# VectorE finishes kv, q and the rotary keys one projection task later in the scan stage of a hybrid attention and mLSTM layer

**Trace summary.** The page is one execution under the profiler, slowest core; times in us unless marked ns, Lnnn a source line. Parts: engine busy times, 40 slices in busy tenths (PEclk is TensorE's granted clock), DMA queues, the critical chain, the costliest instruction groups (busy, mean ns, idle before and its releaser), DMA issues.

```text
span 700.6 us, 12750 instructions; the slowest of 8 cores (692.2 to 700.6 us)
## 1 busy us (share of the span) xinstructions
PE 602.1 (86%) x3735; PEld 292.7 (42%) x3735; DVE 474.9 (68%) x1114; ACT 475.9 (68%) x725; POOL 322.1 (46%) x339
## 2 busy tenths in 40 slices
PE   0443889886778999997799999999999999999994
PEld 0332444643434555553344434443344333334441
DVE  2846944347765647776388768876887666657887
ACT  1200574644646556565699999999999999984554
POOL 5000000043333532123245466666777777746997
PEclk9996899879999999999799999999999999999998
DMA  8997633040009430003890011001100210001333
GB/s 189 183 146 217 163 57 65 3 90 0 1 1 157 28 61 1 2 2 37 96 203 31 0 61 32 32 1 60 31 31 30 61 62 31 0 1 60 123 151 150
DMA packets 32754, 46.47 MB, mean 66 GB/s; under 512 B 9232, under 2 KB 23568, under 8 KB 32496
## 3 DMA queue, kind: packets, MB, share of 16 engines
q1 hardware_dynamic: 16816, 31.52, 15.8%
q0 software_dynamic: 15872, 14.14, 13.9%
HBM read 50.37 MB, written 8.39 MB: 84 GB/s over the span
## 4 chain that ended last, share of the span: by engine, by line
PE 49%; ACT 1%; issue 1%; DVE 1%; DVEq 0%; ACTq 0%
PE pair L1346 19%; PE pair L1362 17%; PE pair L1386 7%; PE pair L1330 2%; ACT PT L1419 1%; PE pair L1384 1%; PE pair L1321 1%; PE pair L1316 1%; PE pair L1311 1%; DVEq L1133 0%; DVE st6o L1563 0%; DVE Q L1487 0%; ACT Vp L1130 0%; ACT Kh L1409 0%; DVE qnT L1548 0%
## 5 line engine op out<-in xcount | busy, mean ns | idle before, releaser
L1419 ACT ACTIVATE PT<-pair 128x1024 bf16<-128x1024 f32 x288 | 277.5, 1021 | 14.9 <-PE pair L1346 12.4
L1362 PE MATMUL pair<-PT,Vp 128*128 128x512 bf16 x576 | 171.4, 379 | 0.3 <-ACT PT L1419 0.3
L1346 PE MATMUL pair<-Q,Kh 128*128 128x512 bf16 x288 | 86.7, 383 | 2.6 <-DVE Q L1487 2.2
L1346 PE MATMUL pair<-Q,Kn 128*128 128x512 bf16 x288 | 85.4, 377 | 0.5 <-ACT PT L1419 0.2
L1362 PEld LDWEIGHTS pair<-PT,Vp 128*128 128x128 bf16 x576 | 55.5, 97 | 69.7 <-issue 2.1
L892 ACT ACTIVATE Cs<-Cst,Et 128x129 bf16<-128x129 f32 x128 | 41.1, 394 | 55.6 <-DVE Cst L973 55.6
L696 POOL TENSOR_TENSOR Vw<-Vtm,wt 128x516 bf16<-128x516 bf16 x36 | 37.6, 1048 | 72.9 <-PE pair L820 72.0
L785 PE MATMUL pair<-uT,WBb 128*128 128x512 bf16 x256 | 61.7, 385 | 0.0
L1386 PE MATMUL pair<-wout,ycatT 128*128 128x512 bf16 x256 | 60.5, 379 | 0.0
L278 PE MATMUL pair<-uT,rope 128*128 128x512 bf16 (+1 forms) x160 | 38.5, 403 | 15.7 <-ACT xmT L429 10.8
L1509 DVE RECIPROCAL rden<-rden 128x512 f32<-128x512 f32 x15 | 50.1, 3343 | 0.0
(11 more groups left out here) (242 smaller groups left out, 1159.2 us busy)
## 6 DMA issues: line engine op xcount, KB each, us to landing
extra<-x SPq DMA_DIRECT2D x8, 512.0 KB, 8.3
ycatT<-w_ada POOLq DMA_DIRECT2D x4, 1024.0 KB, 28.4
out<-rope SPq DMA_DIRECT2D x8, 512.0 KB, 2.8
uT<-x SPq DMA_DIRECT2D x7, 512.0 KB, 4.3
out<-qnT SPq DMA_DIRECT2D x7, 512.0 KB, 2.7
Kh<-x SPq DMA_DIRECT2D x6, 512.0 KB, 12.2
qnT<-x SPq DMA_DIRECT2D x4, 512.0 KB, 4.9
WBb<-w_in POOLq DMA_DIRECT2D x2, 1024.0 KB, 8.6
```

Source lines behind the costliest of these rows:

```text
L1346: m = eng.matmul(SC[g % 2][:, 512 * k:512 * k + 512], lhsT=Kp[hp % 2][a][:, kt * 128:kt * 128 + 128], rhs=Qp[P % 2][a][:], start=True, sto ...
L1362: m = eng.matmul(ACC[a], lhsT=Vp[hp % 2][:, kt, 64 * a:64 * a + 128], rhs=PT[g % 3][:, k, :], start=(kt == 0), stop=(kt == NT - 1))
L1419: eng.activation(out=PT[n % 3][:].rearrange("p k t -> p (k t)"), in_=SC[n % 2][:], func=AF.Exp, scale=ATT_SCALE).then_inc(a_exp, 1)
```

**Old kernel.**

| what | before |
|---|---|
| time, median of 3 | 700.8 us (698.88 to 746.96) |
| profiled execution | 702.14 us; span of its slowest core 700.6 us |
| spans of the 8 cores | 692.2 to 700.6 us |
| TensorE matmul busy (whole span) | 602.1 us (86%) |
| VectorE, ScalarE, GpSimd busy | 474.9 us (68%), 475.9 us (68%), 322.1 us (46%) |

**Reference program.**

```python
def rms_norm(x, g, eps=RMS_EPS):
    xf = x.astype(jnp.float32)
    return (xf * lax.rsqrt(jnp.mean(xf * xf, -1, keepdims=True) + eps)).astype(x.dtype) * g

def mla_project(q_a, kv_a, k_r, g_qa, w_qb, g_kva, w_kvb):
    q = (rms_norm(q_a, g_qa) @ w_qb).reshape(b, t, H_A, DN_A + DR_A)       # q_a: 256 wide
    kv = (rms_norm(kv_a, g_kva) @ w_kvb).reshape(b, t, H_A, DN_A + DV_A)   # kv_a: 128 wide
    return q[..., :DN_A], q[..., DN_A:], kv[..., :DN_A], k_r, kv[..., DN_A:]

# per layer: layer_norm and modulation -> u;  p = u @ w_in, split into q_a, kv_a, k_r, z_a, x_m, o_m, z_m
kr = rope2d(k_r, cos, sin)                       # rotary keys, 32 wide, shared by the heads
att = block_attention(...)                       # 8 heads, dense softmax over 2304 keys
# bidirectional mLSTM, 4 heads of 128, in chunks:
#   num = a_inter * (C q) + (masked q k^T) v ;  C <- a0 * C + sum_s w_s v_s k_s^T ;  h = num / max(|den|, exp(-m))
y = mixer_output(att, z_a, h_f + flip_t(h_b), o_m, xc, z_m, mh_g, skip, w_out)
h_new = layer_norm(ALPHA * h + gate * y) * ln_g + ln_b
```

**Modification.** In VectorE's program the last step of three tasks (the sum of the two rotary products for the keys of a latent block, the product that normalises kv, and the two that normalise q) is taken out of `project(g)` into a new function `normalise(g)`. It is called right after `project` of the next task, wherever `plan()` puts that one. No other engine's program and no buffer is changed.

```diff
                     eng.tensor_tensor(out=rtm[0][64:96, :], in0=bk[64:96, :], in1=rope[64:96, l0:l0 + N], op=ALU.mult).then_inc(v_rope, 1)
                     eng.tensor_tensor(out=rtm[1][64:96, :], in0=bk[96:128, :], in1=rope[96:128, l0:l0 + N], op=ALU.mult).then_inc(v_pj, 1)
+
+            def normalise(g):
+                kind, b, f = projs[g]
+                t0, N = BLOCKS[b]
+                l0 = t0 - 256
+                if kind == "kr" and b >= 1:
                     e.wait_ge(v_rope, 2 * b - 1)
                     e.wait_ge(v_pj, pfree[g][1])
                     eng.tensor_tensor(out=Kh[0][64:96, t0:t0 + N], in0=rtm[0][64:96, :], in1=rtm[1][64:96, :],
                                       op=ALU.add).then_inc(v_rope, 1)
                 elif kind == "stk":
...
                 elif what == "proj":
                     project(n)
+                    if n >= 1:
+                        normalise(n - 1)
                 elif what == "state":
                     state(n)
```

**Predicted.** The prediction took a loop through VectorE, ScalarE and TensorE to bound the scan stage's first ten chunks; savings of 2.8 + 0.75 + 2.4 = 5.95 us gave 694.8 us, range 690.5 to 699.5.

**Outcome.** The edit saved 0.89% of the run time.

| what | before | after |
|---|---|---|
| time, median of 4 | 701.03 us (698.88 to 746.96) | 694.48 us (693.82 to 695.08) |
| ratio after to before, 95% interval | | 0.9911 (0.9899 to 0.9924) |
| profiled execution | 702.14 us | 694.15 us |
| spans of the 8 cores, median | 695.65 us | 689.05 us (687.5 to 692.6) |
| scan stage: first to last mask multiply on VectorE, median of the cores | 169.0 us | 161.9 us |

The medians of the time differ by 6.55 us, less than 2%. The run of 746.96 us was a slow one, which the ratio leaves out: the other three runs of before have a median of 700.80 us, 6.3 us above that of after. Of 7.1 us won in the scan stage, 7.0 lie between chunk 2 and chunk 12, the stretch in which the moved work runs.

A forecast was written before the change was run, and what follows sets the result against it.

The forecast's parts named there:

- 5.95 us for the order: Scan stage's first ten chunks: moving normalisations later in VectorE's order saves 2.8 + 0.75 + 2.4 us, about 6.
- The stretch is a loop through VectorE, and no engine is saturated.: First ten chunks: state update, ScalarE's copies, TensorE, next state form the bound; TensorE busy 57.4 of 78.0 us, VectorE 48.2.
- For blocks 2 and 3 the q pair, 1.41 us, comes off the loop: 2.8 us.: Blocks 2 and 3: pair follows next chunk's state update, so state copy and projection start 1.41 us sooner; 2.8 us both.
- The kv product is worth 0.75 us in block 1, and in block 4 some more.: Blocks 1 and 4: kv step, about 0.74 us, moves behind the state update; 0.75 us for block 1.
- In block 4 the output overtakes the q pair's wait for ScalarE, and most of TensorE's 2.39 us wait goes: 2.4 us with the kv product.: Block 4: ready output precedes VectorE's 2.68 us wait; most of TensorE's 2.39 us wait disappears; 2.4 us, kv step included.
- The slow projection behind that wait, 3.02 us, may give about 1 us more.: Block 4, after TensorE's 2.39 us wait: eight matmuls taking 3.02 us may give about 1 us more.
- Sums of the rotary keys that come later delay nobody.: First ten chunks: each block's rotary-key sum comes later in VectorE's order and delays nobody; no size given.
- The rest hands the gain through to the end.: After the first ten chunks: the following stage is TensorE's, so the gain should be handed through to the end.
- Against it: with fewer pauses TensorE may be granted 2.5% less clock later.: Whole 700.6 us span: lower granted clock would cost some 17 us, ending near 712 us; no separate chance given.

**Why the prediction was right.**

The time forecast was 694.8 us and the measured one 694.48. The main cause is the order of VectorE's queue: the products that finish kv and q no longer stand ahead of a state update or output of the mLSTM scan that is ready to run. VectorE does one mask multiply (the scores times the triangular mask) in each chunk, and the gaps between these show where the time went. By them the order is worth 0.62 (kv, block 1) + 1.27 + 1.27 (q, blocks 2 and 3) + 0.81 (kv, block 4) + 1.41 (q, block 4) = 5.4 us of the 7.1 won in the scan stage. The kv terms were measured with only the kv product moved; the q terms went again when the pairs of blocks 2 and 3, or the pair of block 4, were put back alone.

The remaining 1.7 us go with TensorE's clock. It fell to the lower of its two levels (half clock) in other places than before, and eight matmuls of a projection then took about 3 us in place of 1.89. A new drop lengthened the gap of chunks 4 to 5 by 1.48 us; the drops behind block 3 (8 to 10) and block 4 (11 to 13) went, for 1.56 and 1.67 us. This balance was not forecast. The forecast had 5.95 us for the order, all that its 694.8 us counts, and outside that sum about 1 us for one slow projection. The order gave 0.6 us less and the clock 1.7 us; that the time came out some 0.3 us from the forecast is therefore partly luck.

The steps of the forecast, in short, and what came of each (a ratio is that of a kernel's time to the time of the kernel before):

- "The stretch is a loop through VectorE, and no engine is saturated." Right. Over the whole program ScalarE's 32 waits for VectorE ahead of its scaled copies of the state came to 55.6 us before and 49.6 after. VectorE does not reorder: an operation that needs nothing but its turn waits for all ahead of it. The Trainium skill says this of three engines ("PSUM — Partial Sum Buffer", section "Engine vs sequencer instructions": the queues of ScalarE, VectorE and GpSimd are strict first-in first-out). The trace agrees: in all timelines read here VectorE's operations stand in the order of the program.
- "For blocks 2 and 3 the q pair, 1.41 us, comes off the loop: 2.8 us." Right in kind, a little too large. Each gave 1.27 us: the pair lasts 1.41 us, but the next operation starts 1.32 us after the pair starts, and the rotary sum, which now stands behind the output, takes 0.05 us back. With these two pairs alone put back the two gaps returned from 6.40 to 7.72 and 7.71 us, and the kernel took 697.64 us (ratio 0.994, where the whole change had 0.9911). VectorE never idled in front of these pairs, so what was removed is busy work in the wrong place and not a wait for ScalarE. The forecast's reason holds for block 2, where VectorE's later wait for scores, 2.66 us, takes the pair and is 1.48 us after. In block 3 that wait, 2.27 us, stood behind a half-clock projection, and it is gone altogether; no kernel had this pair at its old place with that projection at full clock, so how much of block 3's gain would be left without the clock is not shown.
- "The kv product is worth 0.75 us in block 1, and in block 4 some more." Measured 0.62 (0.52 to 0.79 core by core) and 0.81. Moved alone it left the time where it was (ratio 0.999, interval 0.996 to 1.002), because a projection that fell to half clock took 1.42 us back. The same drop, at chunks 4 to 5, came in all eight cores of every kernel in which the kv product was moved, the changed kernel included; before it came in none, and with the q pairs alone moved in two. So the kv moves gained about nothing on balance, and with the q pairs alone moved two cores went from chunk 2 to 12 in 60.0 and 60.1 us, as fast as the changed kernel's 60.3. Whether leaving block 1's kv product at its old place would be faster still was not run.
- "In block 4 the output overtakes the q pair's wait for ScalarE, and most of TensorE's 2.39 us wait goes: 2.4 us with the kv product." Measured 1.41 + 0.81 = 2.2 us. The wait of TensorE went down to 0.98 and not to nearly nothing, because the kv product and the output fill only part of VectorE's wait; 0.60 us of it and the pair itself still stand ahead of the next mask multiply. With this pair alone put back the wait was 2.39 us again, the gap 1.41 us longer and the time 696.73 us (ratio 0.9925).
- "The slow projection behind that wait, 3.02 us, may give about 1 us more." It gave 1.67 us in the gaps (11 to 13), but not for the reason given. With block 4's q pair alone put back the 2.39 us wait returned and the projection stayed at full clock in all eight cores, and one core of the kernel before had a wait of 2.38 us there and full clock behind it. So the wait does not fix the drop.
- "Sums of the rotary keys that come later delay nobody." Nearly right: with the sum at its old place the gaps of blocks 2 and 3 were 6.35 and 6.34 us, with the sum later 6.40, so it costs 0.05 us in each.
- "The rest hands the gain through to the end." Right: from the last mask multiply to the end the slowest cores took 378.7 us before and 378.9 after. The stage won 7.1 us, which is at the edge of the interval for the time (0.0076 to 0.0101 of 701.03 us, 5.3 to 7.1 us); the median span of the cores fell by 6.6. It is also the slowest core that sets the time, and the cores enter the scan stage up to 8.5 us apart (first mask multiply at 144.2 to 152.7 us before).
- "Against it: with fewer pauses TensorE may be granted 2.5% less clock later." It did not happen, and no row stood behind the 2.5%. From 340 to 640 us the granted clock was 0.99 to 1.00 in all cores before and 1.00 after; in chunks 2 to 12 the changed kernel had one slow projection in each core, the kernel before up to three.

A reading that the profile suggests and that the runs refute: VectorE's waits for ScalarE's reciprocal root fell from 6.8 to 2.6 us, 4.2 us less, and one might call this the gain. But 1.4 us of it, in front of the first kv product, bought nothing: from the stage's first operation on VectorE to the first mask multiply the cores took 13.69 us before and 13.72 after, as medians. And 2.5 us of the gain came where no such wait was.

**What to carry to other kernels.**

On an engine that works in order, look at each operation that nobody needs soon and ask what stands behind it in the queue that is already ready; its busy time counts there as much as its waiting does. Move it to where the engine waits anyway, and check how much of that wait it can fill. Read the worth of such a move as the gap between two fixed points of the loop, core by core: here most gaps without a clock drop in them repeated within a few hundredths of a microsecond, while with the kv product alone moved the interval of the kernel's time was some 4 us wide (0.996 to 1.002 of 702 us). And look at the gaps that the move should not touch: there the clock took the kv product's gain back.

**What the runs showed of the hardware.**

TensorE's clock made the small terms hard to add. In the kernel before, on its slowest core, the granted clock fell right after a stretch in which TensorE was busy 3.81 of 7.00 us, and after the change it fell elsewhere, right after a pause of 2.90 us (start:end, length, busy time of PE, PEld, DVE, ACT and POOL, granted clock, DMA share, GB/s; two stretches of before, then two of after):

```profile
189.00:196.00 7.00, 3.81 (x35) 2.09 (x33) 6.52 (x15) 3.59 (x9) 1.33 (x2) 1.00 0.00 0
196.00:199.50 3.50, 3.50 (x17) 1.49 (x15) 1.36 (x5) 2.24 (x6) 1.04 (x1) 0.57 0.02 5
```

```profile
165.50:168.40 2.90, 0.03 (x1) 0.00 (x0) 2.59 (x8) 0.60 (x1) 1.46 (x3) 0.99 0.00 0
168.40:172.40 4.00, 3.97 (x20) 2.33 (x21) 1.90 (x7) 1.76 (x5) 0.60 (x1) 0.58 0.01 4
```

A mean of 0.57 or 0.58 is mostly the lower of the two levels, 1.2 GHz against 2.4; eight matmuls of a projection then took 2.7 to 3.6 us in place of 1.89, and one such drop lengthened the gaps by about 1.5 us. One core of the kernel before had no drop behind block 4, and its chunks 2 to 12 took 65.8 us against 67.2 to 67.3 in the other seven.

A pause of the same length can stand ahead of a drop or of none. TensorE's wait ahead of chunk 4's output and the projection behind it, before and then after:

```profile
170.28 0.22 PE L819 MATMUL pair<-Vw,S0m 128*128 128x129 bf16 x1 [2.91 <-DVE S0m L964]
...
170.96 1.89 PE L785 MATMUL pair<-uT,WBa 128*128 128x512 bf16 x8
```

```profile
168.43 0.27 PE L819 MATMUL pair<-Vw,S0m 128*128 128x129 bf16 x1 [2.90 <-DVE S0m L970]
...
169.68 2.92 PE L785 MATMUL pair<-uT,WBa 128*128 128x512 bf16 x8
```

So the length of the pause does not settle whether the clock falls. Moving the kv product alone, which shortened the loop ahead of this place by 0.62 us, brought this drop in all eight cores. The Trainium skill, "TensorE: Matmul & The Clock Gate", section "What's actually happening", says that the engine's default is the throttled clock and that activity releases it. The two drops shown, behind 2.90 us of almost no work and behind a thinly filled stretch, agree with that; the pause of 2.91 us with full clock behind it shows that it does not tell where a drop falls. Which of the drops would fall where was not predicted by anything here, and of the 1.7 us that the clock gave, no run shows that it would come again in another kernel.
